# The softmax's division of a windowed attention as a product with a diagonal, in a three-layer transformer kernel

**Profile.** How to read it: one execution, slowest core, us unless ns; L and a number is a source line. 1 busy time by engine, 2 the same in 40 slices (tenths; PEclk the granted TensorE clock), 3 DMA queues, 4 the chain that set the end, 5 groups by cost and what they waited for, 6 DMA issues and landing times.

```text
span 962.4 us, 19481 instructions
## 1 busy us (share of the span) xinstructions
PE 927.7 (96%) x7681; PEld 873.9 (91%) x7681; DVE 761.0 (79%) x1138; ACT 485.3 (50%) x722; POOL 39.2 (4%) x58
## 2 busy tenths in 40 slices
PE   4898799999999999999999999999999999999997
PEld 2774499999999998988999999999988999999997
DVE  2668669998599997885899877999985799986832
ACT  4545666454423575554755442336655754543432
POOL 0400010000000010000100000003000100000001
PEclk9998899999999999999999999999999999999999
DMA  9997472999579979382279983997876259991911
GB/s 330 380 338 278 161 263 91 318 315 311 188 265 369 337 235 323 95 300 88 89 247 302 319 310 117 371 364 237 242 190 214 89 169 319 305 342 52 393 42 66
DMA packets 147474, 234.95 MB, mean 244 GB/s; under 512 B 6746, under 2 KB 78082, under 8 KB 147410
## 3 DMA queue, kind: packets, MB, share of 16 engines
q1 hardware_dynamic: 145296, 230.87, 70.2%
q0 software_dynamic: 1408, 2.62, 1.0%
q10 hardware_dynamic: 706, 0.58, 0.2%
HBM read 230.73 MB, written 1.05 MB: 241 GB/s over the span
## 4 chain that ended last, share of the span: by engine, by line
PE 83%; DVE 8%; DMA 3%; ACT 3%; issue 2%; POOL 1%; ACTq 0%; DVEq 0%; SPq 0%; POOLq 0%
PE M L1775 21%; PE M L1776 20%; PE M L1777 20%; DVE WL L1086 2%; DMA ADA<-in_ada_w 2%; PE AUX L1910 2%; PE AUX L1943 1%; DVE ACC L1103 1%; PE M L1793 1%; PE M L1795 1%; PE M L1799 1%; PE AUX L2385 1%; DMA RAW<-in_w_ffn_out 1%; POOL SQS L640 1%; PE AUX L1842 1%
## 5 line engine op out<-in xcount | busy, mean ns | idle before, releaser
L675 ACT ACTIVATE WH<-RAW 128x2048 fp32r<-128x2048 f32 x135 | 257.4, 1914 | 228.6 <-DMA RAW<-in_w_down 69.9
L1775 PE MATMUL M<-XH,WH 128*128 128x256 f32 x1248 | 355.8, 285 | 0.7 <-DVE XL L1726 0.7
L1776 PE MATMUL M<-XL,WH 128*128 128x256 f32 x1248 | 353.1, 283 | 0.0
L1777 PE MATMUL M<-XH,WL 128*128 128x256 f32 x1248 | 353.0, 283 | 0.0
L1086 DVE TENSOR_TENSOR WL<-RAW,WH 128x2048 fp32r<-128x2048 f32 x135 | 308.6, 2294 | 44.6 <-ACT WH L675 44.1
L1775 PEld LDWEIGHTS M<-XH,WH 128*128 128x128 f32 x1248 | 239.4, 192 | 5.0 <-issue 4.5
L1776 PEld LDWEIGHTS M<-XL,WH 128*128 128x128 f32 x1248 | 239.4, 192 | 0.1
L1777 PEld LDWEIGHTS M<-XH,WL 128*128 128x128 f32 x1248 | 239.4, 192 | 0.0
L1103 DVE SCALAR_TENSOR_TENSOR ACC<-ADA,COND,ACC 128x512 f32<-128x512 f32 x203 | 152.5, 751 | 7.3 <-DMA ADA<-in_ada_f_w 0.6
L1775 PE MATMUL M<-MH,WH 128*128 (+1 forms) x528 | 150.6, 285 | 1.7 <-DVE WL L1086 1.0
L1776 PE MATMUL M<-ML,WH 128*128 (+1 forms) x528 | 149.4, 283 | 0.0
(11 more groups left out here) (325 smaller groups left out, 1271.1 us busy)
## 6 DMA issues: line engine op xcount, KB each, us to landing
ADA<-in_ada_w SPq DMA_DIRECT2D x72, 1024.0 KB, 6.4
RAW<-in_w_gate SPq DMA_DIRECT2D x44, 512.0 KB, 6.7
RAW<-in_w_up SPq DMA_DIRECT2D x44, 512.0 KB, 8.0
RAW<-in_w_down SPq DMA_DIRECT2D x44, 512.0 KB, 7.7
RAW<-in_w_ffn_in SPq DMA_DIRECT2D x44, 512.0 KB, 7.0
RAW<-in_wqkv_b SPq DMA_DIRECT2D x24, 512.0 KB, 6.1
RAW<-in_w_ffn_out SPq DMA_DIRECT2D x22, 512.0 KB, 7.4
RAW<-in_w_in SPq DMA_DIRECT2D x16, 512.0 KB, 6.8
```

The costliest lines, as they stand in the source:

```text
L675: act.activation(WH[:, s, :], RAW[:, s, :], ACT.Copy).then_inc(h_ready, 1)
L1775: pe.matmul(out_ap, wh, xh, start=start, stop=False, skip_group_check=True)
L1776: pe.matmul(out_ap, wh, xl, start=False, stop=False, skip_group_check=True)
L1777: return pe.matmul(out_ap, wl, xh, start=False, stop=stop, skip_group_check=True)
```

**Old kernel.**

- median of 3 runs: 964.06 us (963.73 to 966.02)
- the profiled execution's own time: 964.15 us
- its span in the trace: 962.4 us
- TensorE (PE) busy: 927.7 us, 96%
- VectorE (DVE) busy: 761.0 us, 79%
- ScalarE (ACT) busy: 485.3 us, 50%
- GpSimd (POOL) busy: 39.2 us, 4%
- PE's share of the chain that ended last: 83%, DVE 8%, DMA 3%, ACT 3%

**Task.**

```python
def block_fn(i):                      # i = 0, 1: the 128-query blocks
    s = jnp.einsum('bqkgd,bskd->bkgqs', qb, kb).astype(jnp.float32) * scale
    valid = band & (start - BLOCK + k_idx >= 0)
    s = jnp.where(valid, s, -jnp.inf)
    sink_col = jnp.broadcast_to(sink_logit, s.shape[:-1] + (1,))
    p = jax.nn.softmax(jnp.concatenate([s, sink_col], axis=-1), axis=-1)[..., :-1]
    o = jnp.einsum('bkgqs,bskd->bqkgd', p.astype(vb.dtype), vb)
    return o.reshape(B, BLOCK, N_Q_A * HEAD_DIM)
```

**Change tried.** The exponentials in PR are no longer multiplied by the reciprocals. Instead a diagonal matrix is written for each of a pair's four reciprocals (two heads, two query blocks), as identity times reciprocal, 128x512 in one instruction; and the turn of PR, a transpose against the identity, becomes a matmul of PR as the stationary operand with that diagonal as the moving one. GpSimd writes the diagonals of the pairs 0 to 6, VectorE that of pair 7. The two buffers of diagonals lie in TMP, which nothing else uses in this stretch. Both heads of a pair now wait for one instruction, where each head waited for its own two.

```diff
+        DIAG = TMP[:, 0:4, :].rearrange("p (b q) (h t) -> p b (q h) t", b=2, h=2)
...
+        def shares_on_diagonal(engine, b):
+
+            rows = IDENT.unsqueeze(1).to_broadcast([P, 4, P])
+            return engine.tensor_tensor(DIAG[:, b % 2, :, :], rows, SM[:, b % 2, 5, :].unsqueeze(2).to_broadcast([P, 4, P]), ALU.mult)
...
+            for b in range(7):
+                pool.wait_ge(sa_r, b + 1)
+                if b >= 2:
+                    pool.wait_ge(sa_tr, 2 * (b - 1))
+                shares_on_diagonal(pool, b).then_inc(sa_dg, 1)
             for n in range(1, 5):
                 square_sum(n)
...
                 dve.wait_ge(sa_t, b + 1)
+                if b >= 2:
+                    dve.wait_ge(sa_dg, b - 1)
                 dve.reciprocal(SM[:, p, 5, :], SM[:, p, 4, :]).then_inc(sa_r, 1)
-                dve.wait_ge(sa_r, b + 1)
-                for e in range(2):
-                    for blk, lo, hi in ((0, 0, P), (1, P, 3 * P)):
-                        dve.tensor_scalar(PR[:, p, e, lo:hi], PR[:, p, e, lo:hi], SM[:, p, 5, 2 * e + blk:2 * e + blk + 1], None,
-                                          ALU.mult).then_inc(sa_pn, 1)
+                if b == 7:
+                    dve.wait_ge(sa_dg, b)
+                    dve.wait_ge(sa_r, b + 1)
+                    dve.wait_ge(sa_tr, 2 * (b - 1))
+                    shares_on_diagonal(dve, b).then_inc(sa_dg, 1)
...
             def sa_turn(b):
                 for e in range(2):
-                    pe.wait_ge(sa_pn, 4 * b + 2 * e + 2)
+                    if e == 0:
+                        pe.wait_ge(sa_dg, b + 1)
                     if b >= 1:
                         pe.wait_ge(sa_ptc, 2 * (b - 1) + e + 1)
                     for blk in range(3):
                         cols = slice(blk * P, blk * P + P)
-                        mm = pe.transpose(AB4[:, e, cols], PR[:, b % 2, e, cols], IDENT)
+                        mm = pe.matmul(AB4[:, e, cols], PR[:, b % 2, e, cols], DIAG[:, b % 2, 2 * e + (blk > 0), :], start=True, stop=True)
                     mm.then_inc(sa_tr, 1)
```

**After the run.** The edit hardly moved the run time (+0.30%).

| | before | changed |
|---|---|---|
| median of 20 runs each, side by side | 965.86 us | 968.28 us |
| ratio | | 1.0030, 95% interval 1.0020 to 1.0041 |
| profiled execution: time, span | 964.15, 962.4 us | 966.43, 964.6 us |
| PE busy | 927.7 us | 931.9 us |
| DVE busy | 761.0 us | 755.0 us |

The kernel became slower, by 2.9 us (1.9 to 4.0) by the ratio; the two medians alone differ by 2.4. VectorE got its relief, 6.0 us less busy time; TensorE got 4.2 us more.

The account below looks back on a forecast made before the run. The prediction took a ring of engines, none full, to bound the stretch; 0.6 us earlier, the rest hidden, then +1.0, +1.0 and +0.3 made +1.7 us together, arriving whole as TensorE is full afterwards: 965.8 us, range 963.6 to 969.0.

Parts of the forecast that it names:

- ring: First attention, about 80 to 119 us: TensorE, VectorE and ScalarE hand each head pair round, about 3.6 us each.
- to the turn of pair 3: Turn at 98.20 us: VectorE freed of two divisions, less the slower diagonal, makes it about 0.6 us earlier.
- to pair 4: The turn behind that at 98.20 us: TensorE's modulation block stands before it and hides the rest.
- to pairs 5 and 6: Rings to these pairs, with GpSimd's diagonal in them: grow from 3.6 to 4.6 us, +1.0 each.
- to pair 7: Last ring: grows by 0.3 us, with VectorE's own diagonal of some 0.8 us in place of 0.56.
- VectorE's relief: On VectorE, in the ring: the change takes 1.01 us of its work per pair away.
- the turn with a diagonal as moving operand should cost TensorE what it did: TensorE's turn of each pair: claimed no added time when it takes a diagonal as moving operand.
- GpSimd's diagonal: Put into the ring by the change: estimated 1.5 us for 128x512, up to 2 beside a busy VectorE.
- The rival: GpSimd writes the diagonal in about 1 us, rings stay as they were, VectorE's relief alone is left: 963.2 us.

**Why the time rose by 2.9 us, and where the forecast erred.**

**The cause.** In the first attention each pair of heads waits for the one before it in a ring: turn, rows, read-out, reciprocal, next turn. The change made the turn a float32 matmul, and a float32 matmul of a 128x128 block leaves two records where a transpose leaves one. Six blocks took 1.60 us in place of 1.00 (0.87 where nothing interrupts them). With the changed kernel's turn put back to a transpose, and all diagonals still written and waited for (the division is then left out of the computation), the kernel took 964.07 us beside 965.26 us before, ratio 0.9992 (0.9976 to 1.0008), against 1.0030 (1.0020 to 1.0041) with the matmul. So in the changed kernel the loss goes with the matmul turn. The same turn put alone into the kernel before did not bring a loss in plain time; what the traces show of that stands below.

**The number was right, in part by luck.** The forecast was 965.8 us, 963.6 to 969.0, that is 1.7 us above the 964.06 us of three runs; 968.28 us was measured, 2.4 to 2.9 us above the kernel before. The ratio of 1.0030 lies on the border between "within 0.3%", to which the forecast gave 0.70, and "slower by over 0.3%", to which it gave 0.26. Its sum ran along the turns of the eight pairs, and by the first starts of the turns in the two first traces its terms came out so: to the turn of pair 3, 0.6 us earlier was forecast and 0.0 measured; to pair 4, where the loss was to be hidden, 0 and +0.6; to pairs 5 and 6, +1.0 each and +1.2 and +1.1; to pair 7, +0.3 and +0.8. The terms together are +1.7 and +3.7. From the turn of pair 7 to the output projection the changed kernel was 1.1 us shorter, as its clock stayed at 2.4 GHz there and that of the kernel before did not; the forecast had no such term. What held is that VectorE's relief did not shorten the kernel, 6.0 us less busy time notwithstanding, as VectorE is only one station of the ring.

**Wrong: "the turn with a diagonal as moving operand should cost TensorE what it did".** This is the step that failed. The turn took 1.60 us and not 1.00. The trace of the kernel before held the answer, in two lines, those of a float32 product with the values, here with the count of their records:

```profile
L2160 PEld LDWEIGHTS AUX<-PT,VA x32: 132/136/232, 88.5 to 117.5; 128*64 128x64 f32 x32
L2160 PE MATMUL AUX<-PT,VA x32: 272/323/476, 88.5 to 117.7; 128*64 128x128 f32 x32
```

That line of the program is called 16 times (8 pairs, 2 heads) and has 32 records; the transposes are called 48 times and had 48. The shortest record, 272 ns, is the same for both, so the duration of one does not show it. The Trainium skill, "FP8 and Floating Point Precision", section TensorE Precision Notes, gives true FP32 four passes. The trace shows two records to a call, and by time 1.60 / 0.87 = 1.8 times a transpose; how many passes a record holds no run shows. The Trainium skill, "TensorE: Matmul & The Clock Gate", section Terms, names a transpose mode that is 4 times faster for FP32. Here the transposes were faster by 1.8 and not by 4; whether they run in that mode no run shows.

**Wrong in size, the other way: GpSimd's diagonal.** 1.5 us was estimated for 128x512, twice the 0.74 us of a 128x256 instruction; seven of them took 1.04 to 1.13 us. The Trainium skill, "GPSIMD Engine Reference", section Elementwise — side-by-side cycle accounting, has 4497 ns for 2048 float32 elements with two inputs; an estimate from that page, a quarter of it, is 1.12 us, and the trace agrees. That the two errors met is luck: the forecast rings of pairs 5 and 6 were 4.6 us, that to pair 6 took 4.75, and of its growth 0.6 are the turn and about 0.5 the longer wait from the reciprocal's end to the turn (1.16 us, from 111.32 to 112.48, against 0.64 before). The last ring, where VectorE writes the diagonal, was to grow by 0.3 us and grew from 3.58 to 4.42.

**The rival, 963.2 us if GpSimd needs about 1 us.** Its condition came true and its time did not: it stood on the same cheap turn. That time was 0.9 us below the kernel before; with the transposes put back, the changed kernel was 0.8 us faster (2.3 faster to 0.8 slower), though its rings took 4.0 us where GpSimd wrote and did not stay at 3.6.

**The relief that was to bring the turn of pair three forward by 0.6 us.** From the turn of pair 0 to that of pair 3 the kernel before takes 13.5 us, the one with diagonals and transposes 12.6, the one with the matmul turn alone 13.8 and 13.5, and the changed one 13.5. By these traces VectorE's relief was worth 0.9 us there, and the longer turns of the pairs 0 to 2, nearly free without it, spent it. That is one reason why the two parts cost more together than apart; from the turn of pair 3 to that of pair 7 they nearly add (15.5 before, 17.9 with the turn alone, 16.4 with the diagonals alone, 19.2 with both).

**What the plain sum hides.** With the division left on VectorE and the turn alone made a matmul, the rings grew by 0.6 us each, yet the time stayed: ratios 0.9999 (0.9983 to 1.0016) and 1.0008 (0.9995 to 1.0021). Its executions had a mean clock of 0.991 against 0.987 before. In both traces of the kernel before the clock falls to 1.2 GHz at about 113 or 114 us and stays there for 3 us or more, behind a stretch in which TensorE mostly waited, and the work from the last turn to the output projection takes 5.3 and 4.7 us; at 2.4 GHz it takes 4.2 with the longer turn, and 3.4 with the transposes. By a line fitted through all executions, at the same clock the turn alone costs 1.4 to 2.3 us and both parts 4.2.

The traces give the turn alone more. An estimate of the kernel before at 2.4 GHz, its two first stretches and the 3.4 us of the transposes, is 13.51 + 15.48 + 3.43 = 32.4 us from the turn of pair 0 to the projection; with the turn alone it was 35.86, 3.4 us more. One reason is the line's slope, 0.49 us for 0.001 of mean clock. In the first trace of the kernel before, the lower level behind the last turn cost 2.6 us (11.92 us from that turn to the projection's first product of line 1775, 125.60 us, against 9.29 with diagonals and transposes at 2.4 GHz) for 0.0035 of mean clock, 0.75 us for 0.001. At that price the higher clock of 0.0034 and 0.0043 would hide more, and the turn alone would cost about 2.3 and 3.5 us. This is an estimate: it holds only as far as the clocks of all executions differ in this stretch, which is known of two traces of either kernel. Open is what decides whether the clock falls there: the kernel with diagonals and transposes waited as long (TensorE busy for 0.22 of 2.00 us from 112 to 114) and kept 2.4 GHz.

A single pair of traces misleads here. In the first two, the changed kernel is 1.3 us behind at that product (126.91 us) and, at the same products, still 1.05 us behind at 340 us; from 344 to 348 us its clock falls to 1.2 GHz (0.72 and 0.50 in the two halves), and it is 2.60 us behind at 350 us. The first trace of the kernel before has no such fall there. In the second traces it is the other way round: the kernel before has it, at 342 us, and the changed one has not.

**What to carry to other kernels.**

Before a transpose is replaced by a matmul that scales on the way, count the records to a call in the trace and not the time of one record: in float32 the matmul took 1.8 times as long, and here it stood in the ring. An engine's relief counts only at the station where the ring waits for it, and it is soon spent on another station that the same change makes longer. With differences of some tenths of a per cent, compare the mean granted clock of the executions, and where in the traces it falls, before a plain "same" is read as "free".

**What was not expected of the hardware.**

- A float32 matmul of a 128x128 block against a 128x128 moving operand left two records, a float32 transpose of the same block one: 12 in 1.60 us and 6 in 0.87 us, both at the full clock. The stationary load took 192 ns a record against 141.
- GpSimd wrote 128x512 float32 in 1.04 us with both inputs read through broadcasts, the reciprocal along the row and the identity along the blocks; VectorE took 0.69 us for the same.
- The mean granted clock of an execution moved between 0.982 and 0.996 over all these kernels, and 0.001 of it went with about 0.5 us of the time; the fall to 1.2 GHz behind the last turn (from 114 us in the first trace of the kernel before) cost 0.75 us for 0.001.
